# Decay levels of a gated recurrent layer on TensorE: fewer, larger groups of small matmuls, and narrower tiles for the last two masked levels

## The chip, the cores and the metric

The kernel runs on all 8 cores of one Trainium2 chip, each core on its own 128 positions of the sequence, with no exchange between cores. The metric is the device time in microseconds (us) of the slowest core. Before the change it is 481.48 us, the median of two runs (481.16 and 481.8).

## The reference

A decoder trunk of two layers over 1024 positions of width 1024. Layer A projects the normalized input into queries, forget gates, values, output gates and a memory query, and mixes them with a gated linear recurrence; layer B is sliding-window attention with sinks on a shared K/V. Both attend to 256 memory tokens too. What matters here is the recurrence of layer A (8 heads of 128) and the window scores of layer B:

```python
def step(state, xs):                        # one chunk, per head
    qc, kc, vc, lfc = xs                    # lfc: log of the forget gates
    cum = jnp.cumsum(lfc, axis=2)
    inter = jnp.einsum('bhtk,bhkv->bhtv', qc * jnp.exp(cum), state)
    diff = cum[:, :, :, None, :] - cum[:, :, None, :, :]
    decay = jnp.exp(jnp.where(causal[:, :, None], diff, -jnp.inf))
    scores = jnp.einsum('bhtsk,bhsk->bhts', qc[:, :, :, None, :] * decay, kc)
    intra = jnp.einsum('bhts,bhsv->bhtv', scores, vc)
...
scores = jnp.einsum('bnqhgd,bnkhd->bnhgqk', qb, k2) * (SWA_HEAD_DIM ** -0.5)   # window of 128
```

The decay sits inside the sum over the key channel, so a pair (query t, key s) needs q_t times exp(cum_t - cum_s) times k_s in each channel.

## The kernel before, in words

**Jobs.** Every large projection is a chain of 128x512 matmuls on TensorE over 8 or 12 blocks of 128 channels, three matmuls a block (high part by high part, high by low, low by high, lines 447 to 449 and 468 to 470), into one of four PSUM banks Z. ScalarE rounds each weight unit to its high part (`w_high`, line 911), VectorE makes the low part (`w_low`, line 1398), SyncE loads the raw units into 6, later 8, slots as TensorE frees them. `jobs(...)` takes a dictionary `between`: after block n of the loop it issues the small work listed under n. A job pair (two output tiles, six matmuls a block) is a stage such as v0, v1, mq, gm; `single` runs one tile, three matmuls a block. I write "v1 group 2, block 3" for such a place. The engines' orders are all written by hand: each engine executes its list in order, and a semaphore wait holds up all that stands behind it on that engine.

**Side work.** Small matmuls write to four other PSUM banks S. `begin(name)` takes the next bank in turn and waits until the one used four names earlier has been read.

**Levels.** The recurrence over a core's two windows of 128 positions is computed without a scan: for two batches b of four heads there are two "diagonal" products (`diagonal`, plain q by k, of which `diag` keeps t = s) and eight levels l. Level l handles the pairs that lie in one block of 2 times 2^l positions but in different halves of it; a level needs its own rescaled keys and queries. The chain of a level goes over four engines:

- VectorE, `dif(b, l)` (line 1544; 1537 for the last): differences of the running sums, into one of three buffers E2[l % 3]. It waits until TensorE has finished level l - 3.
- ScalarE, `level(b, l)` (lines 1023, 1024): the exponentials.
- GpSimd (lines 2048, 2049; 2044 for the last): times keys and queries; signals `s_hat`.
- TensorE, `level(b, l)` (line 590 on, through `tiles`, line 573 on, whose matmuls are line 578): the products of four heads into one bank.
- VectorE, `merge(b, l)` (line 1578; 1566 for the last): a predicated copy of the wanted entries into PT.

`tiles` computes only square blocks along the diagonal of each head's 128x128 product: 32x32 blocks for levels 0 to 4, 64x64 for level 5, whole 128x128 for levels 6 and 7. All operands are f32; the trace shows two matmul instructions for each call.

In batch 0 the level work lies in stage v0, in batch 1 in stage v1; the diagonals go out after block 0 of group 1, and each level alone at a block of its own (level 7 of batch 0 directly ahead of `state`, the 24 products of the past state, line 614, which trace as 48 instructions). `mix` (lines 631 to 634) then forms the outputs in stages f1 and mq. `w_low(16 + 8 * b, ...)` on VectorE stands ahead of the first merge.

**Scores.** In layer B `scores(ch, m)` (line 761) issues four matmuls of half a half's heads, in two banks; VectorE adds the window (`mask`), takes the maxima (`maxima`), and ScalarE the exponentials (`swa_exp`), after which it copies the turned memory query out of its bank.

Of the kernel before, what the change touches and what calls it, by code (L numbers as in the profile page):

```python
# [27 lines left out]
P = 128  # L28
# [26 lines left out]
TILE = 32  # L55
# [57 lines left out]
def build(nc, t):  # L113
    ctx = ExitStack()
    with ctx:
# [105 lines left out]
        MHI = at("MHI", A2, [P, KB, MT], F32R)  # L221
        MLO = at("MLO", A2 + 8, [P, KB, MT], F32R)
# [51 lines left out]
        s_side = sem("s_side")  # L274
# [133 lines left out]
        def _(pe):  # L408
# [157 lines left out]
            def kd_turn(h):  # L566
                def work():
                    for part, tbs in enumerate((range(4), range(4, PB))):
                        turn(("kd", h, part), [KP[h % 2][:, tb * P:(tb + 1) * P] for tb in tbs],
                             lambda: pe.wait_ge(s_kd, h + 1))  # L570
                return work

            def tiles(out, size, keys, queries):

                for i in range(4):
                    for first in range(0, P, size):
                        part = slice(first, first + size)
                        ins = mm(out[part, i * P + first:i * P + first + size], keys[:, i, part], queries[:, i, part],  # L578
                                 start=True, stop=True)
                return ins  # L580

# [8 lines left out]
            def level(b, l):  # L590
                def work():
                    e = E2[l % 3]
                    pe.wait_ge(s_hat, LEVELS * b + l + 1)
                    out = begin(("lv", b, l))
                    tiles(out, min(P, max(TILE, 2 << l)), e[:, 0], e[:, 1]).then_inc(s_side, 1)
                return work

            def turned_values(b):
                def work():
                    job_taken(pe, JOB[f"v{b}"] + TB - 1)  # L600
                    pe.wait_ge(s_flip, 1)
                    out = begin(("vr", b))
                    mm(out, flip[:, :], VW[:, 1, b * HALF:(b + 1) * HALF], start=True, stop=True).then_inc(s_side, 1)
                return work
# [14 lines left out]
            def mix(b, w):  # L619
                def work():  # L620
                    for tb in range(PB, TB):
                        job_taken(pe, JOB[f"v{b}"] + tb)
                    side_taken(pe, ("lv", b, LEVELS - 2), ("lv", b, LEVELS - 1), ("st", b))
                    if w:
                        side_taken(pe, ("vr", b))
                    pe.wait_ge(s_qc, b + 1)
                    out = begin(("o", b, w))
                    for i in range(4):
                        h = 4 * b + i
                        o = out[:, i * P:(i + 1) * P]  # L630
                        mm(o, PT[:, i, w, :], VW[:, w, h * P:(h + 1) * P], start=True, stop=False)
                        if w == 1:
                            mm(o, PT2[:, i, :], VW[:, 0, h * P:(h + 1) * P], start=False, stop=False)
                        ins = mm(o, T[:, 1, b, 1 - w, i, :], ST[:, i, :], start=False, stop=True)
                    ins.then_inc(s_side, 1)
                return work
# [3 lines left out]
            for b in range(2):  # L640
                f, v = f"f{b}", f"v{b}"
                for i in range(4 * b):
                    between = ({1: [turned_values(0)], 2: [mix(0, 0)], 5: [mix(0, 1)]}, {}, {2: [kd_turn(4)]}, {3: [kd_turn(5)]})[i]
                    head_job(f_job(4 + i, 0), UNIT[f], i * P, last=(i == 3), between=between)
                diagonals, levels = [diagonal(b, 0), diagonal(b, 1)], [[level(b, l)] for l in range(LEVELS)]
                steps = ({4: [kd_turn(6)]},
                         {0: diagonals, 3: [kd_turn(7)], 6: levels[0]},
                         {0: levels[1], 3: levels[2], 5: levels[3], 7: levels[4]},
                         {2: levels[5], 4: levels[6], 6: levels[7], 7: [state(1)]}) if b else (
                         {},  # L650
                         {0: diagonals, 3: levels[0], 4: [kd_turn(3)], 6: levels[1]},
                         {1: levels[2], 4: levels[3], 7: levels[4]},
                         {2: levels[5], 5: levels[6], 7: levels[7] + [state(0)]})
                for g in range(4):
                    jobs([(JOB[v] + tb, x_of(xhi, tb), x_of(xlo, tb)) for tb in (2 * g, 2 * g + 1)], UNIT[v], last=(g == 3),
                         between=steps[g])
# [55 lines left out]
            def pair(name, lhs_hi, lhs_lo, between, ready=None, ch=0, units=4, order=range(KB)):  # L712

                jobs([(JOB[name] + 2 * ch + w, win(lhs_hi, w), win(lhs_lo, w)) for w in range(2)], UNIT[name] + units * ch,
                     between=between, ready=ready, order=order)
# [2 lines left out]
                return parts[1][:, :, 2 * P:]  # L718

            xw = window_x(xhi), window_x(xlo)  # L720
            pair("mq", *xw, {0: [turned_values(1)], 1: [mix(1, 0)], 4: [mix(1, 1)]})
            pair("gm", *xw, {4: [mq_turn(0)], 5: [mq_turn(1)]})
            pair("mk0", MHI, MLO, {}, ready=lambda k: pe.wait_ge(s_mlo, k + 1))
            pair("mv0", MHI, MLO, {2: [km_turn(0, 0), km_turn(0, 1)], 4: [mem_scores(0, 0)], 5: [mem_scores(0, 1)],
# [74 lines left out]
            def single(name, ch, between, ready=None):  # L799

                jobs([(JOB[name] + ch, own(BHI), own(BLO))], UNIT[name] + 4 * ch, between=between, ready=ready)
# [2 lines left out]
            single("bq0", 0, {1: [h_turn(0, 0)], 2: [h_turn(0, 1)]}, ready=lambda k: pe.wait_ge(s_blo, k + 1))  # L804
            pair("kv", KHI, KLO, {}, ready=lambda k: side_taken(pe, ("h", 1, k // 4), ("h", 0, k // 4)))
            single("bq1", 0, {1: [bq_turn(0)], 3: [km_turn(1, 0)], 4: [km_turn(1, 1)], 7: [k_turn]})
            single("bmq", 0, {2: [s_(0, 0)], 5: [s_(0, 1)], 7: [bq_turn(1)]})
            pair("mv1", MHI, MLO, {0: [mqb_turn], 1: [s_(1, 0)], 3: [s_(1, 1)], 5: [p_(0, 0)], 6: [p_(0, 1)], 7: [mem_scores(2, 0)]})
            single("bg", 0, {0: [p_(0, 2)], 1: [p_(0, 3)], 2: [mem_scores(2, 1)], 4: [p_(1, 0)], 5: [p_(1, 1)], 6: [p_(1, 2)], 7: [p_(1, 3)]})
            single("bg", 1, {1: [mem_turn(2, 0)], 3: [mem_turn(2, 1)], 6: [swa_mix(0)]})  # L810
            single("bgm", 0, {0: [gb_turn(0)], 1: [swa_mix(1)], 3: [mem_mix(2)], 6: [gb_turn(1)]})
# [575 lines left out]
        def _(dve):  # L1387
# [234 lines left out]
            for b in range(2):  # L1622
# [61 lines left out]
                    q_scale(3)  # L1684
                decay_keys(4 * b + 3)
                dif(b, 1)
                diag(b, 0)
                diag(b, 1)
                dif(b, 2)
                w_low(16 + 8 * b, 18 + 8 * b)  # L1690
                for l in range(LEVELS):
                    merge(b, l)
                    if l + 3 < LEVELS:
                        dif(b, l + 3)
                    if l == 5:
                        carry(b)
                    if b == 0 and l == 1:
                        clamp(QE[:, 2, :], s_qe, 3, s_qclamp)
                        clamp(QE[:, 3, :], s_qe, 4, s_qclamp)
                    if b == 0 and l == 3:  # L1700
                        q_gate(2)
                        q_gate(3)
# [422 lines left out]
```

## Time and profile before

| | us |
|---|---|
| median of the two timed runs | 481.48 |
| profiled execution, its own time | 479.62 |
| its span, slowest core (core 1) | 477.7 |
| spans of the eight cores | 475.0 to 477.7 |
| TensorE busy in the span | 468.3 (98%) |
| VectorE, ScalarE, GpSimd busy | 342.1, 301.7, 60.9 |
| mean granted TensorE clock, by core | 0.997 to 0.999 |

The span runs from the first to the last instruction of one core; the profiled execution's own time is 1.9 us above it. Durations of matmuls in the trace overlap, as the engine is pipelined, so what a piece of TensorE work costs is read from the distance between starts and not from the duration column.

### The profile page before, as it was taken

To read this page: it belongs to the slowest core of one execution; us is meant where nothing else is said; L and a number is where in the kernel's file an instruction comes from. 1 tells how busy PE (TensorE), PEld (TensorE's weight loads), DVE (VectorE), ACT (ScalarE), POOL (GpSimd) and SP (SyncE) were. 2 spreads that over 40 slices of the span, in tenths; PEclk is the share of its full clock that TensorE was granted. 3 is DMA by queue.
4 is the path that set the end of the run, shared out by engine and by line. 5 is a ranking of instruction groups with operands and counts; after the bars stand their busy time and mean duration, and the time that the engine had idled before them with its cause. 6 is when DMAs were issued, how large, how long until landed. Compare 5 with 4: busy or idle time off the path is not lost.

```text
span 477.7 us, 7328 instructions; the slowest of 8 cores (475.0 to 477.7 us)
## 1 busy us (share of the span) xinstructions
PE 468.3 (98%) x2820; PEld 386.0 (81%) x2820; DVE 342.1 (72%) x529; ACT 301.7 (63%) x471; POOL 60.9 (13%) x39
## 2 busy tenths in 40 slices
PE   8999999999999999999999999999999999999995
PEld 8787899777888888887888888888878877787674
DVE  1588899989653565689444464668776997897795
ACT  2694878657433446473536595875577876679773
POOL 0000000196800000077900000000000000000000
PEclk9999999999999999999999999999999999999999
DMA  6971545200310004000345655535548778747981
GB/s 152 249 232 42 176 135 147 72 1 1 112 67 0 1 0 143 35 1 1 95 155 217 196 180 174 220 133 181 176 172 246 236 236 261 253 157 202 215 259 51
DMA packets 22517, 66.69 MB, mean 140 GB/s; under 512 B 4179, under 2 KB 4563, under 8 KB 22099
## 3 DMA queue, kind: packets, MB, share of 16 engines
q1 hardware_dynamic: 22483, 66.23, 44.7%
q8 instruction: 23, 0.38, 0.4%
q14 instruction: 11, 0.09, 0.1%
HBM read 65.69 MB, written 0.52 MB: 139 GB/s over the span
## 4 chain that ended last, share of the span: by engine, by line
PE 84%; DVE 7%; DMA 5%; ACT 2%; issue 2%; SPq 0%; DVEq 0%; ACTq 0%
PE Z L447 18%; PE Z L449 17%; PE Z L448 17%; PE S L425 4%; PE Z L468 3%; PE Z L470 3%; PE Z L469 3%; PE S L614 2%; DVE w_lo L1398 2%; PE S L578 2%; DMA x_raw<-in_x 2%; DMA w_raw<-in_b_out 2%; PE Z L527 1%; PE Z L530 1%; PE Z L535 1%
## 5 line engine op out<-in xcount | busy, mean ns | idle before, releaser
L1398 DVE TENSOR_TENSOR w_lo<-w_raw,w_hi 128x1024 fp32r<-128x1024 f32 x107 | 130.4, 1251 | 30.7 <-ACT w_hi L911 30.5
L911 ACT ACTIVATE w_hi<-w_raw 128x1024 fp32r<-128x1024 f32 x107 | 109.8, 1056 | 23.5 <-DMA w_raw<-in_a_in 8.2
L447 PE MATMUL Z<-w_hi,XS 128*128 128x512 f32 x192 | 78.8, 410 | 0.5 <-issue 0.5
L449 PE MATMUL Z<-w_hi,XS 128*128 128x512 f32 x192 | 75.1, 391 | 0.0
L448 PE MATMUL Z<-w_lo,XS 128*128 128x512 f32 x192 | 74.9, 390 | 0.0
L2048 POOL TENSOR_TENSOR E<-E,T 128x512 f32<-128x512 f32 x14 | 25.9, 1848 | 175.1 <-ACT E L1024 174.6
L447 PEld LDWEIGHTS Z<-w_hi,XS 128*128 128x128 f32 x192 | 36.1, 188 | 8.0 <-issue 1.1
L449 PEld LDWEIGHTS Z<-w_hi,XS 128*128 128x128 f32 x192 | 36.0, 188 | 7.8
L448 PEld LDWEIGHTS Z<-w_lo,XS 128*128 128x128 f32 x192 | 36.1, 188 | 6.6 <-issue 0.2
L468 PE MATMUL Z<-XS,w_hi 128*128 128x512 f32 x80 | 32.2, 402 | 0.0
L470 PE MATMUL Z<-XS,w_lo 128*128 128x512 f32 x80 | 31.2, 390 | 0.0
L469 PE MATMUL Z<-XS,w_hi 128*128 128x512 f32 x80 | 31.2, 390 | 0.0
L1544 DVE TENSOR_TENSOR E<-CW 128x512 f32<-128x512 f32 x28 | 26.5, 984 | 0.0
L447 PE MATMUL Z<-w_hi,MHI 128*128 128x512 f32 x64 | 26.2, 409 | 0.0
L449 PE MATMUL Z<-w_hi,MLO 128*128 128x512 f32 x64 | 25.0, 391 | 0.0
L448 PE MATMUL Z<-w_lo,MHI 128*128 128x512 f32 x64 | 25.0, 390 | 0.0
L2049 POOL TENSOR_TENSOR E<-E,T 128x512 f32<-128x512 f32 x14 | 24.8, 1771 | 0.0
L1023 ACT ACTIVATE E<-E 128x512 f32<-128x512 f32 x14 | 9.1, 651 | 24.3 <-DVE E L1544 24.3
L447 PE MATMUL Z<-w_hi,BHI 128*128 128x512 f32 x48 | 21.1, 439 | 0.0
L447 PE MATMUL Z<-w_hi,OHI 128*128 128x512 f32 x48 | 19.3, 403 | 0.6 <-DVE w_lo L1398 0.3
L554 PE MATMUL Z<-XS,w_hi 128*128 128x256 f32 x64 | 18.4, 288 | 0.6 <-DVE w_lo L1398 0.6
L449 PE MATMUL Z<-w_hi,BLO 128*128 128x512 f32 x48 | 18.9, 393 | 0.0
(309 smaller groups left out, 1001.8 us busy)
## 6 DMA issues: line engine op xcount, KB each, us to landing
w_raw<-in_a_in SPq DMA_DIRECT2D x39, 512.0 KB, 3.6
w_raw<-in_b_in SPq DMA_DIRECT2D x24, 512.0 KB, 4.9
w_raw<-in_mem_kv SPq DMA_DIRECT2D x16, 512.0 KB, 4.7
w_raw<-in_a_out SPq DMA_DIRECT2D x12, 512.0 KB, 3.3
w_raw<-in_b_out SPq DMA_DIRECT2D x16, 256.0 KB, 5.9
x_raw<-in_x SPq DMA_DIRECT2D x7, 512.0 KB, 15.1
w_raw<-in_kv SPq DMA_DIRECT2D x4, 512.0 KB, 4.8
w_raw<-in_b_out SPq DMA_DIRECT2D x4, 512.0 KB, 7.5
```

The source lines that it names most:

```text
L425: ins = nc.tensor.transpose(out[:, i * P:(i + 1) * P], b, ident[:, :])
L447: mm(bank(j), hi(k), wh, start=(n == 0), stop=False)
L448: mm(bank(j), hi(k), wl, start=False, stop=False)
L449: ins = mm(bank(j), lo(k), wh, start=False, stop=end)
L468: mm(bank(j + half), wh, xhi[half][:, k, :], start=(k == 0), stop=False)
L469: mm(bank(j + half), wh, xlo[half][:, k, :], start=False, stop=False)
L470: ins = mm(bank(j + half), wl, xhi[half][:, k, :], start=False, stop=(k == KB - 1))
L911: A(w_hi[slot(u)][:, :, :], w_raw[slot(u)][:, :, :], ACT.Copy).then_inc(s_w_hi, 1)
L1398: TT(w_lo[slot(u)][:, :, :], w_raw[slot(u)][:, :, :], w_hi[slot(u)][:, :, :].bitcast(F32), ALU.subtract)\
L1544: ins = TT(e, c[:, :, :, f, :], c[:, :, :, 1, 0:1].to_broadcast([P, 2, n, half]), ALU.subtract)
L2048: GT(e[:, :, 0, :], e[:, :, 0, :], first[:, :, 0, :], ALU.mult)
L2049: GT(e[:, :, 1, :], e[:, :, 1, :], second[:, :, 1, :], ALU.mult).then_inc(s_hat, 1)
```

## The change

Levels are issued two at a time: the diagonals with level 0, then 1 with 2, 3 with 4, 5 with 6, and level 7 with `state`, at 5 places of each batch. `tiles` gets an argument `across`: for levels 5 and 6 (halves of 32 and 64 positions) it computes only the blocks of keys in one half by queries in the other, so that level 5 takes four 32x32 tiles a head where it took two of 64x64, and level 6 two 64x64 tiles a head where it took one of 128x128. On VectorE `dif(b, 2)` moves ahead of the two `diag`, and `w_low(16 + 8 * b, ...)` behind `merge(b, 0)` and `dif(b, 3)`. The three `mix` that stand earliest move by one or two blocks. In layer B the two `scores` of a half are issued together, at block 3.

```diff
-            def tiles(out, size, keys, queries):
+            def tiles(out, size, keys, queries, across=0):
                 for i in range(4):
                     for first in range(0, P, size):
-                        part = slice(first, first + size)
-                        ins = mm(out[part, i * P + first:i * P + first + size], keys[:, i, part], queries[:, i, part],
+                        part, other = slice(first, first + size), slice(first ^ across, (first ^ across) + size)
+                        ins = mm(out[part, i * P + other.start:i * P + other.stop], keys[:, i, part], queries[:, i, other],
                                  start=True, stop=True)
...
-                    tiles(out, min(P, max(TILE, 2 << l)), e[:, 0], e[:, 1]).then_inc(s_side, 1)
+                    half = 1 << l
+                    across = half if TILE <= half < P else 0
+                    tiles(out, max(TILE, half), e[:, 0], e[:, 1], across).then_inc(s_side, 1)
...
-                    between = ({1: [turned_values(0)], 2: [mix(0, 0)], 5: [mix(0, 1)]}, {}, ...
+                    between = ({1: [turned_values(0)], 3: [mix(0, 0)], 5: [mix(0, 1)]}, {}, ...
                 steps = ({4: [kd_turn(6)]},
-                         {0: diagonals, 3: [kd_turn(7)], 6: levels[0]},
-                         {0: levels[1], 3: levels[2], 5: levels[3], 7: levels[4]},
-                         {2: levels[5], 4: levels[6], 6: levels[7], 7: [state(1)]}) if b else (
+                         {3: [kd_turn(7)], 6: diagonals + levels[0]},
+                         {3: levels[1] + levels[2]},
+                         {0: levels[3] + levels[4], 5: levels[5] + levels[6], 7: levels[7] + [state(1)]}) if b else (
                          {},
-                         {0: diagonals, 3: levels[0], 4: [kd_turn(3)], 6: levels[1]},
-                         {1: levels[2], 4: levels[3], 7: levels[4]},
-                         {2: levels[5], 5: levels[6], 7: levels[7] + [state(0)]})
+                         {3: diagonals + levels[0], 4: [kd_turn(3)]},
+                         {1: levels[1] + levels[2], 7: levels[3] + levels[4]},
+                         {5: levels[5] + levels[6], 7: levels[7] + [state(0)]})
...
-            pair("mq", *xw, {0: [turned_values(1)], 1: [mix(1, 0)], 4: [mix(1, 1)]})
+            pair("mq", *xw, {0: [turned_values(1)], 3: [mix(1, 0)], 6: [mix(1, 1)]})
...
-            single("bmq", 0, {2: [s_(0, 0)], 5: [s_(0, 1)], 7: [bq_turn(1)]})
-            pair("mv1", MHI, MLO, {0: [mqb_turn], 1: [s_(1, 0)], 3: [s_(1, 1)], 5: [p_(0, 0)], ...
+            single("bmq", 0, {3: [s_(0, 0), s_(0, 1)], 7: [bq_turn(1)]})
+            pair("mv1", MHI, MLO, {0: [mqb_turn], 3: [s_(1, 0), s_(1, 1)], 5: [p_(0, 0)], ...
...                                                                   (VectorE)
                 dif(b, 1)
+                dif(b, 2)
                 diag(b, 0)
                 diag(b, 1)
-                dif(b, 2)
-                w_low(16 + 8 * b, 18 + 8 * b)
                 for l in range(LEVELS):
                     merge(b, l)
                     if l + 3 < LEVELS:
                         dif(b, l + 3)
+                    if l == 0:
+                        w_low(16 + 8 * b, 18 + 8 * b)
```

## Rows read from the trace of the kernel before

**Rows 1.** The page, busy time of TensorE: busy us (share of the span), instructions.
```profile
PE 468.3 (98%) x2820; PEld 386.0 (81%) x2820; DVE 342.1 (72%) x529; ACT 301.7 (63%) x471; POOL 60.9 (13%) x39
```

**Rows 2.** Waits of TensorE, whole span: total us, times, longest.
```profile
PE Z L447 <- issue: 0.8, 2, 0.5
```

**Rows 3.** TensorE in order of time, diagonals of batch 0: start us, us, line, work.
```profile
94.88 0.40 PE L449 MATMUL Z<-w_hi,XS 128*128 128x512 f32 x1
95.20 0.76 PE L578 MATMUL S<-T 128*32 128x32 f32 x64
...
96.23 0.39 PE L448 MATMUL Z<-w_lo,XS 128*128 128x512 f32 x1
```

**Rows 4.** TensorE in order of time, level 0 of batch 0.
```profile
99.89 0.39 PE L449 MATMUL Z<-w_hi,XS 128*128 128x512 f32 x1
100.21 0.46 PE L578 MATMUL S<-E 128*32 128x32 f32 x32
...
100.93 0.39 PE L448 MATMUL Z<-w_lo,XS 128*128 128x512 f32 x1
```

**Rows 5.** TensorE in order of time, on both sides of level 5 of batch 0.
```profile
124.03 0.39 PE L449 MATMUL Z<-w_hi,XS 128*128 128x512 f32 x1
...
125.30 0.39 PE L448 MATMUL Z<-w_lo,XS 128*128 128x512 f32 x1
```

**Rows 6.** TensorE in order of time, on both sides of level 6 of batch 0.
```profile
128.95 0.39 PE L449 MATMUL Z<-w_hi,XS 128*128 128x512 f32 x1
...
130.30 0.40 PE L448 MATMUL Z<-w_lo,XS 128*128 128x512 f32 x1
```

**Rows 7.** The chain of waits, the state's products: start us, us, what.
```profile
133.85 5.36 PE S L614 x48
```

**Rows 8.** TensorE in order of time, one group of window scores.
```profile
403.58 0.40 PE L449 MATMUL Z<-w_hi,BLO 128*128 128x512 f32 x1
403.90 1.13 PE L761 MATMUL S<-KTS,QT 64*128 64x256 f32 x8
...
405.31 0.39 PE L448 MATMUL Z<-w_lo,BHI 128*128 128x512 f32 x1
```

**Rows 9.** VectorE in order of time, batch 1: merges and differences.
```profile
217.42 1.30 DVE L1544 TENSOR_TENSOR E<-CW 128x512 f32<-128x512 f32 x2
218.65 0.74 DVE L1578 COPY_PREDICATED PT<-level_mask,S 128x256 f32<-128x256 uint8 x1
...
222.10 0.43 DVE L1578 COPY_PREDICATED PT<-level_mask,S 128x256 f32<-128x256 uint8 x1
...
226.16 2.80 DVE L1544 TENSOR_TENSOR E<-CW 128x512 f32<-128x512 f32 x2
```

**Rows 10.** ScalarE in order of time, batch 1, the exponentials of level 6.
```profile
228.99 0.64 ACT L1023 ACTIVATE E<-E 128x512 f32<-128x512 f32 x1 [2.25 <-DVE E L1544]
229.53 0.62 ACT L1024 ACTIVATE E<-E 128x512 f32<-128x512 f32 x1
```

**Rows 11.** GpSimd in order of time, batch 1, the multiplications of level 4.
```profile
223.44 1.57 POOL L2048 TENSOR_TENSOR E<-E,T 128x512 f32<-128x512 f32 x1
224.97 1.75 POOL L2049 TENSOR_TENSOR E<-E,T 128x512 f32<-128x512 f32 x1
```

**Rows 12.** VectorE in order of time, stage gm: weight units 30 and 31.
```profile
262.20 2.36 DVE L1398 TENSOR_TENSOR w_lo<-w_raw,w_hi 128x1024 fp32r<-128x1024 f32 x2 [1.66 <-ACT w_hi L911]
```

**Rows 13.** TensorE in order of time, stage gm, first matmul of block 4.
```profile
267.94 0.39 PE L447 MATMUL Z<-w_hi,XS 128*128 128x512 f32 x1
```

**Rows 14.** VectorE in order of time, stage mv1: weight units 81 and 82.
```profile
412.40 2.35 DVE L1398 TENSOR_TENSOR w_lo<-w_raw,w_hi 128x1024 fp32r<-128x1024 f32 x2
```

**Rows 15.** TensorE in order of time, stage mv1: first matmul of block 2, fourth score group.
```profile
414.62 0.50 PE L447 MATMUL Z<-w_hi,MHI 128*128 128x512 f32 x1
...
417.57 1.14 PE L761 MATMUL S<-KTS,QT 64*128 64x256 f32 x8
```

**Rows 16.** ScalarE in order of time: the copy of the turned memory query.
```profile
416.60 0.58 ACT L1170 ACTIVATE MQB<-S 128x512 f32<-128x512 f32 x1
```

More of the change, by code:

```diff
@@ L642, in _ @@
                 for i in range(4 * b):
-                    between = ({1: [turned_values(0)], 2: [mix(0, 0)], 5: [mix(0, 1)]}, {}, {2: [kd_turn(4)]}, {3: [kd_turn(5)]})[i]
+                    between = ({1: [turned_values(0)], 3: [mix(0, 0)], 5: [mix(0, 1)]}, {}, {2: [kd_turn(4)]}, {3: [kd_turn(5)]})[i]
                     head_job(f_job(4 + i, 0), UNIT[f], i * P, last=(i == 3), between=between)
@@ L806, in _ @@
             single("bq1", 0, {1: [bq_turn(0)], 3: [km_turn(1, 0)], 4: [km_turn(1, 1)], 7: [k_turn]})
-            single("bmq", 0, {2: [s_(0, 0)], 5: [s_(0, 1)], 7: [bq_turn(1)]})
-            pair("mv1", MHI, MLO, {0: [mqb_turn], 1: [s_(1, 0)], 3: [s_(1, 1)], 5: [p_(0, 0)], 6: [p_(0, 1)], 7: [mem_scores(2, 0)]})
+            single("bmq", 0, {3: [s_(0, 0), s_(0, 1)], 7: [bq_turn(1)]})
+            pair("mv1", MHI, MLO, {0: [mqb_turn], 3: [s_(1, 0), s_(1, 1)], 5: [p_(0, 0)], 6: [p_(0, 1)], 7: [mem_scores(2, 0)]})
             single("bg", 0, {0: [p_(0, 2)], 1: [p_(0, 3)], 2: [mem_scores(2, 1)], 4: [p_(1, 0)], 5: [p_(1, 1)], 6: [p_(1, 2)], 7: [p_(1, 3)]})
```

## The prediction, made before the changed kernel ran

> **What bounds the kernel now.** I read the page's busy times first: TensorE is busy for 98% of the span, no other engine for more than 72% [rows 1]. Then its waits: even the largest in the middle of the kernel add up to 0.8 us [rows 2]. So TensorE's own stream sets the end, and an edit is worth what it takes out of that stream, as long as nothing it waits for comes later. Third, since durations overlap, I read the stream by the distance between starts. Between the diagonals and level 0 there are 16 undisturbed steps from 96.23 to 99.89 us, 0.229 us each [rows 3, 4].
>
> **What a group of small matmuls costs.** I take the start of the last large matmul ahead of it, the start of the second behind it, and subtract two steps (0.458):
> - 32 instructions of a 32-wide level: 100.93 - 99.89 - 0.458 = 0.58 us [rows 4].
> - 64 of them (the two diagonals, two banks, two waits, one place): 96.23 - 94.88 - 0.458 = 0.89 us [rows 3].
>
> The second 32 therefore cost 0.31 us, 10 ns each, and 0.58 - 0.31 = 0.27 us is paid once for leaving the large matmuls and coming back. That fixed part is what pairing removes. The same reading gives:
> - level 5, 16 instructions of 64 wide: 125.30 - 124.03 - 0.458 = 0.81; without the fixed part 0.54, 34 ns each [rows 5].
> - level 6, 8 of 128 wide: 130.30 - 128.95 - 0.458 = 0.89 [rows 6]. In the state's run one 128-wide instruction takes 5.36 / 48 = 0.112, times 8 = 0.89 [rows 7]; full-width groups have no fixed part. So nothing is gained where level 7 and the state join in batch 1.
>
> **The change, part by part, on TensorE.**
> 1. Diagonals with level 0, levels 1 with 2, 3 with 4: one fixed part less each, 3 x 0.27 = 0.81 us a batch, 1.62 in both.
> 2. Levels 5 and 6: 0.81 + 0.89 = 1.70 us now. Afterwards one fixed part, level 5 as 32 narrow instructions (0.31), level 6 as 16 of 64 wide (0.54): 1.12. Gain 0.58 a batch, 1.16 in both. No row shows tiles whose columns come from elsewhere than their rows; the rows of the diagonal tiles are the nearest and I take their price, since stationary width and moving length are equal. The bounds are no gain in width (1.70 - 0.27 = 1.43 for the pair, gain 0.27), and 0.85 if the pair's own fixed part vanished too.
> 3. Scores: a group costs 405.31 - 403.58 - 0.458 = 1.27 us for 8 instructions [rows 8]. The rows show no pair of them, so the fixed part is bounded: 0 as for full width, and at most 1.27 - 8 x 0.112 = 0.37, if instructions of twice the length of rows 7 run two at a time on the two halves of the rows. It looks like rows 4 on both sides (0.32 before the first, 0.34 after the return), so I take 0.27, twice: 0.54.
>
> The sum is 1.62 + 1.16 + 0.54 = **3.3 us** of TensorE time. Moving the three mixes changes no count.
>
> Where level 5's narrow tiles meet level 6's wider ones within a pair, the rows show no such meeting; I take no price, and a full fixed part (0.27, twice) as the bound. The Trainium skill (TensorEngine Tiling, Key Properties) says that changing the tiling mode drains the engine, which by the fixed part of rows 4 would make the sum 2.8 instead of 3.3. A second rule there (TensorEngine Tiling, Instruction Overhead) speaks against cutting level 5 finer: about 60 cycles for each matmul however short, which as an estimate is 25 ns; rows 3 and 4 show 10 ns for each 32-wide instruction, so here the measurement decides against it.
>
> **What the moves delay.** Each engine's list is fixed, so I follow every level from its release (level l - 3 done on TensorE) to its products. The links: merge 1.1 us for levels 0 and 1 (two copies 0.55 apart), 0.7 after that; the difference 1.3 us while GpSimd rests, 2.8 while it multiplies; exponentials 0.54 + 0.62 = 1.2; multiplications 1.53 + 1.75 = 3.3 [rows 9 to 11]. That makes 6.5 to 8.0 us for level 6, 6.9 to 8.4 for level 4.
> - Batch 0: from levels 1+2 to 3+4, and from there to 5+6, six blocks of six steps lie (8.2 us), with 0.3 before and 0.3 after for the partner levels: 8.8 us. It holds, by 0.4 to 2.3 us.
> - Batch 1: five blocks each (6.9 us) and the same 0.6, plus some 0.2 for going back and forth: 7.7 us. Level 4 and level 6 are late by up to 0.7 or early by up to 1.2. Level 5 is released a level earlier than it need be, and level 7 has two blocks more, 2.7 us, against a last multiplication of about 2.9.
> - The diagonals' `diag` on VectorE now waits for TensorE three or six blocks later. Queued behind it are merge(0), dif(3) and w_low of two units; dif(2) was moved ahead of it, so levels 0 to 2 don't wait, and those units serve the stage after this one. Free: cover of many blocks. GpSimd also gets an idle VectorE beside it for level 0.
> - mix(1, 1) two blocks later (2.7 us) holds ScalarE's o_copy and, behind it, w_high(30) and VectorE's w_low(30). That unit would be ready at 262.20 + 1.2 + 2.7 = 266.1, block 4 of gm asks for it at 267.94 [rows 12, 13]: 1.8 us to spare. SyncE's loads are released by TensorE's own jobs and shift with it.
> - Scores of half 1 at block 3: the maxima of half 0 stand ahead of w_low(81), which came at 412.40 + 1.2 = 413.6, one us ahead of its use at 414.62 [rows 14, 15]. That use moves forward by the group that stood ahead of it (1.3 us) and by a fixed part, while the maxima gain 0.4 from the earlier second scores: a wait of 0.1 to 0.3. The fourth score group needs the bank of the memory query, whose copy ends at 416.60 + 0.58 = 417.2, already only 0.4 ahead of 417.57 [rows 15, 16]; afterwards both come some 0.5 earlier, a tie. The second maxima then run 0.6 later against VectorE's list; the weight units behind them have about as much to spare.
>
> I charge 0.3 us in all for these: 0.1 to 0.2 in batch 1, the rest in mv1. Bounds are 0 and 2.2 (0.7 twice in batch 1, 0.8 around the scores). The result is 3.3 - 0.3 = 3.0 us less.
>
> The profiled execution took 479.62 us, 1.9 under the median of 481.48, for a span of 477.7. The sum is a difference inside that span, so I take it off both: 476.6 by that execution, and 481.5 - 3.0 = **478.5 us** as the forecast of the median.
>
> **The rivals.**
> - **Forecast: pairing pays, waits are small.** For it: TensorE has no gaps to fill, and rows 3 show a pair at the price I use. Its own range goes from 3.3 + 0.5 to 3.3 - 1.2 us of gain, 477.6 to 479.4. Chance 0.60.
> - **The fixed part belongs to each level, not each place.** Then a second wait and bank in the pair cost as much as a return, and only narrower tiles pay, (1.70 - 0.54 - 0.31 - 0.54) x 2 = 0.6 us: 480.9. Against it speak the diagonals. The skill's rule on the drain is a part of it, at the 32-to-64 meeting alone. Chance 0.10.
> - **Levels 4 and 6 of batch 1 come late.** TensorE waits 0.7 at two places and 0.8 near the scores: 481.5 - 3.3 + 2.2 = 480.4. For it speaks that all differences of rows 9 that fall beside a multiplication take 2.8; against it that the one of level 4 is mostly free of it. Chance 0.18.
> - **The supply chain sets the pace: slower.** Place: the two five-block gaps of batch 1. If VectorE still has the preceding difference in hand when the release comes (another 2.8 us at each), the chain takes up to 10.8 and TensorE waits 2.6 to 3.1 at both, some 5.5 us against 3.3 gained: 483.7. It decides once the chain takes over 9.4 us from release to use, and then nothing of TensorE's time is left to gain in this stage. Against it: by the links above VectorE is idle when level 1 and level 3 finish. Chance 0.07.
> - **More than I count**, if the fixed part of the scores is 0.37 and no wait arises, or the switch itself is dearer than the two steps show: 4 to 5 us, 477.0. Chance 0.05.
>
> **The numbers.** The range 477.0 to 480.9 holds the forecast, the late levels and the edge of the second rival; beyond it lie the slower case and the tails. A measurement here can tell about 2%, 9.6 us, from no change. No case comes near that in either direction: faster 0.02, within 0.96, slower 0.02, the small chances for something I have not seen.
>
> **What would show it.** In the changed trace: the 23 places of levels and scores on TensorE become 12; the start-to-start reading of the diagonals with level 0 should be near 1.2 us, of levels 1+2 near 0.89, of 5+6 near 1.12, of two scores near 2.3. TensorE's idle time before line 578 should be under 0.3 us in all; if it names GpSimd, the third or fourth rival is right, at levels 4 and 6 of batch 1. Idle time before line 447 named for w_lo near 413 us would be the wait in mv1. If the stream gains 3 us and the end doesn't, the tail, where gates and weight units of the last projection meet, has taken it back, and I would be wrong in holding that all shifts with TensorE.

## The result, and the profile after

The changed kernel takes **477.49 us** (median of 11 executions), the kernel before 479.92 (10). The ratio is 0.9933, 95% interval 0.9916 to 0.995: 3.2 us less, 2.4 to 4.0. Forecast were 3.0 less and 478.5. Three of the 11 executions ran with a die at a lower clock; without them the median is 477.08, and the ratio and all the medians further down leave such executions out. The profiled execution took 476.77 us for a span of 475.0, against 479.62 for 477.7.

The page of the changed kernel, busy times, and then its chain by engine (the chain of work that ended last):

```profile
PE 465.4 (98%) x2868; PEld 385.2 (81%) x2868; DVE 335.8 (71%) x529; ACT 300.0 (63%) x471; POOL 56.8 (12%) x39
...
PE 74%; DVE 12%; DMA 5%; ACT 4%; issue 2%; SPq 2%; DVEq 0%; ACTq 0%
```

TensorE is still busy for 98% and lost 2.9 us [rows 1], although it has 48 instructions more. The chain now passes through VectorE and ScalarE in mv1 and bg as well, where the two waits below stand; before, TensorE held 84% of it and VectorE 7%. TensorE's stream in order of time, first diagonals with level 0 of batch 0, then levels 5 with 6, then two groups of scores:

```profile
99.25 0.39 PE L449 MATMUL Z<-w_hi,XS 128*128 128x512 f32 x1
99.57 0.76 PE L578 MATMUL S<-T 128*32 128x32 f32 x64
100.18 0.46 PE L578 MATMUL S<-E 128*32 128x32 f32 x32
100.57 0.50 PE L447 MATMUL Z<-w_hi,XS 128*128 128x512 f32 x1
100.90 0.40 PE L448 MATMUL Z<-w_lo,XS 128*128 128x512 f32 x1
...
127.46 0.39 PE L449 MATMUL Z<-w_hi,XS 128*128 128x512 f32 x1
127.78 1.07 PE L578 MATMUL S<-E 128*32 128x32 f32 x48
...
129.12 0.40 PE L448 MATMUL Z<-w_lo,XS 128*128 128x512 f32 x1
...
401.54 0.39 PE L449 MATMUL Z<-w_hi,BLO 128*128 128x512 f32 x1
401.86 2.00 PE L763 MATMUL S<-KTS,QT 64*128 64x256 f32 x16
...
404.13 0.40 PE L448 MATMUL Z<-w_lo,BHI 128*128 128x512 f32 x1
```

Read as in the prediction (start of the last large matmul ahead to start of the second behind, less two steps, here 0.454 us), the first place costs 100.90 - 99.25 - 0.454 = 1.20 us. All places read in this way, before and after:

| place | before, us | after, us | predicted after |
|---|---|---|---|
| diagonals, level 0 | 0.90 + 0.59 | 1.20 | 1.2 |
| levels 1, 2 | 0.60 + 0.59 | 0.90 | 0.89 |
| levels 3, 4 | 0.59 + 0.60 | 0.90 | 0.89 |
| levels 5, 6 | 0.82 + 0.90 | 1.21 | 1.12 |
| levels, a batch | 5.59 | 4.21 | 1.39 less |
| two groups of scores | 1.28 + 1.27 | 2.14 | 2.3 |
| level 7 and state, batch 1 | 0.90 + 5.37 | 6.26 | no gain |

The stream thus shrinks by 2 x 1.38 + 2 x 0.42 = 3.6 us. Two new waits give back 0.79. The first is at block 2 of mv1, in TensorE's order of time of the slowest core:

```profile
410.12 0.40 PE L449 MATMUL Z<-w_hi,MLO 128*128 128x512 f32 x1
410.63 0.49 PE L447 MATMUL Z<-w_hi,MHI 128*128 128x512 f32 x1
410.97 0.39 PE L448 MATMUL Z<-w_lo,MHI 128*128 128x512 f32 x1
```

The first two starts lie 0.51 us apart where a step is 0.23, so 0.28 us is waited, though the second row carries no bracket. The step after the wait is longer too, 0.34, as it is after a group of small matmuls. Read to the second matmul behind it, as the places are, the wait costs 410.97 - 410.12 - 0.454 = 0.40. The chain of waits of the same kernel names what was late (start us, us, what):

```profile
409.45 1.14 DVE w_lo L1400
410.63 0.49 PE Z L447
```

The second wait stands in stage bg, ahead of the turn of the window probabilities. TensorE, then ScalarE, in order of time; the bracket is the idle time and its releaser:

```profile
427.95 0.40 PE L449 MATMUL Z<-w_hi,BLO 128*128 128x512 f32 x1
428.54 0.63 PE L425 MATMUL S<-ident,SM 128*128 128x128 f32 x4 [0.19 <-ACT PMB L1180]
...
429.24 0.39 PE L448 MATMUL Z<-w_lo,BHI 128*128 128x512 f32 x1
...
425.29 1.05 ACT L913 ACTIVATE w_hi<-w_raw 128x1024 fp32r<-128x1024 f32 x1
426.24 1.25 ACT L1164 ACTIVATE VM<-Z,mr 128x512 f32<-128x512 f32 x2
427.39 0.46 ACT L1180 ACTIVATE PMB<-S,mmax 128x256 f32<-128x256 f32 x1
...
427.83 0.47 ACT L1180 ACTIVATE PMB<-S,mmax 128x256 f32<-128x256 f32 x1
```

The turn needs the PSUM bank that holds memory scores until mem_exp(2, 0) (L1180) has read them, and on ScalarE this stands behind the window exponentials, a weight unit and two copies of VM. From 427.95 to 428.54 lie 0.59 us where a step is 0.23, so 0.36 is waited, more than the bracket's 0.19. Read to the second large matmul behind, this turn costs 429.24 - 427.95 - 0.454 = 0.84, and the next one, which waits for nothing, 0.45: 0.39 for the wait.

**Stages by landmarks.** The time until the second turn of decayed keys (that of head 1) spreads over 71.6 to 75.7 us between all cores and kernels, more than the whole gain; in the changed kernel alone it is 71.7 to 73.9. Behind it most cores agree (in the second stretch within 0.11 us), so I compare distances between landmarks of TensorE's stream, medians of 8 cores:

| kernel | keys (head 1) to turned values 0 | to turned values 1 | first MQ turn to first GB turn | whole stretch, keys to GB turn |
|---|---|---|---|---|
| before | 68.21 | 105.81 | 174.89 | 370.72 |
| after | 66.75 | 104.36 | 174.75 | 367.63 |
| difference | -1.46 | -1.45 | -0.14 | -3.09 |

Batch 0, batch 1 and the scores lie in these three stretches. The prices and waits above give 3.6 - 0.79 = 2.8 of the 3.09: 1.38 of 1.45 in each batch and 0.05 of 0.14 in the third stretch. Where the other 0.3 comes from stays open. The third stretch is the least certain: with unchanged scores (e1, below) it was 174.62, 0.27 under the kernel before. Its cores differ by one wait for a weight unit near 352 us, which in the kernel before is 0.46 us on core 0 and none on core 7, and in the changed kernel 0.77 and none.

### The profile page after: what moved, and what is told of

Read it like the earlier page. It is cut to its first block, busy times and chain, and to the rows that moved or that the text cites. A ratio compares the mean times of both kernels' runs of the same rounds, so it can differ in the third digit from the quotient of the medians.

```text
span 475.0 us, 7424 instructions; the slowest of 8 cores (471.9 to 475.0 us)
## 1 busy us (share of the span) xinstructions
PE 465.4 (98%) x2868; PEld 385.2 (81%) x2868; DVE 335.8 (71%) x529; ACT 300.0 (63%) x471; POOL 56.8 (12%) x39
## 4 chain that ended last, share of the span: by engine, by line
PE 74%; DVE 12%; DMA 5%; ACT 4%; issue 2%; SPq 2%; DVEq 0%; ACTq 0%
PE Z L447 17%; PE Z L449 16%; PE Z L448 16%; DMA x_raw<-in_x 4%; PE S L425 3%; DVE w_lo L1400 3%; PE Z L468 3%; PE Z L470 3%; PE Z L469 3%; PE S L616 2%; PE S L578 2%; DMA w_raw<-in_b_out 2%; DVE SQ L1417 1%; DVE SM L1916 1%; DVE smax L1922 1%
## 5 line engine op out<-in xcount | busy, mean ns | idle before, releaser
L2051 POOL TENSOR_TENSOR E<-E,T 128x512 f32<-128x512 f32 x14 | 25.3, 1807 | 178.5 <-ACT E L1026 178.4
L1580 DVE COPY_PREDICATED PT<-level_mask,S 128x256 f32<-128x256 uint8 x28 | 13.2, 532 | 14.2 <-issue 14.0
L2052 POOL TENSOR_TENSOR E<-E,T 128x512 f32<-128x512 f32 x14 | 21.7, 1553 | 0.0
```

The costliest lines, as they stand in the source:

```text
L2051: GT(e[:, :, 0, :], e[:, :, 0, :], first[:, :, 0, :], ALU.mult)
L2052: GT(e[:, :, 1, :], e[:, :, 1, :], second[:, :, 1, :], ALU.mult).then_inc(s_hat, 1)
```

## The experiments

The times stand beside those of the kernel before, run together with them: 479.60 us for e1 to e4, 479.43 for e5 to e7 and e10, 480.05 for e9 and e11 to e13. Times of one execution say little about a microsecond; there the stretches carry the argument. "Stretch" is the last column of the table above.

**e1: the narrow tiles alone**, in the kernel before, every level at its old place.

```diff
-tiles(out, min(P, max(TILE, 2 << l)), e[:, 0], e[:, 1])
+tiles(out, max(TILE, half), e[:, 0], e[:, 1], across)
```

> The kernel before with only the new tiles of levels 5 and 6, every level still at a place of its own. Read start to start with two steps taken off, a lone 32-wide level costs 0.59 us before and a lone 64-wide one 0.82. Theory A (the fixed part belongs to a place with narrow tiles, 0.29 us, and the instructions cost 10 ns at 32 wide, 33 ns at 64 wide): level 5 falls from 0.82 to 0.59, level 6 from 0.90 to 0.82, 0.6 us in both batches together, and no wait appears. If so, the pair of levels 5 and 6 in the changed kernel (1.21) holds 1.21 - (0.59 + 0.82 - 0.29) = 0.09 us for the meeting of two tile sizes. Rival B (taking the columns from the other half has a price of its own): level 5 above 0.65 and level 6 at or above 0.90, no gain, and then the pair's surplus is not the meeting.

478.45 us (one execution); the two stretches of the batches are 0.32 and 0.30 us shorter than before. On one of the eight cores level 3 of batch 1 waited 0.4 us for GpSimd, which I had not expected. TensorE in order of time, batch 1, level 5 and level 6:

```profile
231.07 0.39 PE L449 MATMUL Z<-w_hi,XS 128*128 128x512 f32 x1
231.38 0.46 PE L578 MATMUL S<-E 128*32 128x32 f32 x32
232.11 0.39 PE L448 MATMUL Z<-w_lo,XS 128*128 128x512 f32 x1
...
234.40 0.39 PE L449 MATMUL Z<-w_hi,XS 128*128 128x512 f32 x1
234.72 0.69 PE L578 MATMUL S<-E 128*64 128x64 f32 x16
235.67 0.39 PE L448 MATMUL Z<-w_lo,XS 128*128 128x512 f32 x1
```

Level 5 costs 232.11 - 231.07 - 0.454 = 0.59, the price of every other 32-wide level, so columns from elsewhere than the rows cost nothing extra. Level 6 costs 0.82 for 0.90. Cutting finer therefore saves 0.23 + 0.08 = 0.31 a batch. As a pair they would cost 0.59 + 0.82 - 0.28 = 1.13; they cost 1.21, so 0.08 is the meeting of the two widths.

**e2: the levels alone**: the changed kernel with the four groups of scores at their old blocks.

```diff
-single("bmq", 0, {3: [s_(0, 0), s_(0, 1)], 7: ...})
+single("bmq", 0, {2: [s_(0, 0)], 5: [s_(0, 1)], 7: ...})
```

> The changed kernel with the four score groups as they were before, so levels in pairs and narrower tiles alone. Theory A (TensorE's stream sets the end and the level part is worth 2.76 us of it, 1.38 a batch, as the changed trace shows): 2.7 to 2.8 us below the kernel before, ratio 0.994, and no wait of TensorE on the window scores' stage; the whole change then gains only 0.2 us more than this. Rival B (something behind the levels takes part of their gain back, the tail or the loads): under 2 us, ratio above 0.996.

476.69 us, ratio 0.9928 (0.9906 to 0.9949); stretch 3.24 less. Of this 2.90 lies in the two batches (1.46 and 1.44) and 0.30 in the third stretch, where this kernel is the same as the one before, so the levels are worth 2.9. The whole gain is the levels'.

**e3: the scores alone**, the reverse: the kernel before with its scores paired.

> The kernel before with only the window scores of a half in one group. Theory A (pairing saves 0.42 us a half on TensorE, 0.84, and two new waits, 0.28 at block 2 of mv1 for the low part of unit 81 and 0.39 in bg for a PSUM bank of the memory scores, take 0.67 back): the time falls by 0.2 us, ratio 0.9996, same within the interval, with both waits in the trace. Rival B (those waits came from the levels' earlier finish and not from the scores): no such waits, 0.84 us less, ratio 0.998.

479.64 us, ratio 0.9996 (0.9985 to 1.0007); stretch 0.07 less. The pair costs 2.14 as in the changed kernel, and both waits are there without any change of the levels. By the prices the scores' 0.84 less 0.79 of waits leaves 0.05, and the third stretch shows nothing (174.90 for 174.89).

**e4: prices by width**: the changed kernel with levels 1 and 2 cut 128 wide, 3 and 4 cut 64 wide (the wider tiles hold zeros beside the blocks, as level 6's did).

```diff
-tiles(out, max(TILE, half), ...)
+size = P if l in (1, 2) else 2 * TILE if l in (3, 4) else max(TILE, half)
+tiles(out, size, ...)
```

> The changed kernel, with levels 1 and 2 as whole 128x128 products and levels 3 and 4 as 64x64 tiles along the diagonal: wider than needed, same results, to read prices off pairs. Theory A (fixed part 0.29 us for a place with narrow tiles whatever their width, none at full width): levels 1+2 cost 2 x 0.90 = 1.8 us a pair (0.90 before), levels 3+4 cost 0.29 + 2 x 0.53 = 1.35. Rival B (the fixed part depends on the shape and is 0.42 at 64 wide, as two score groups in one showed, with 25 ns an instruction): levels 3+4 cost 0.42 + 2 x 0.40 = 1.22. Both: the whole run is 2.5 to 2.7 us longer than the changed kernel; if full width had a fixed part too, levels 1+2 would be below 1.65.

479.04 us (one execution); the stretch is 2.8 us longer than in the changed kernel. TensorE in order of time, levels 1 with 2 of batch 0, then 3 with 4 of batch 1:

```profile
109.47 0.39 PE L449 MATMUL Z<-w_hi,XS 128*128 128x512 f32 x1
109.69 1.95 PE L578 MATMUL S<-E 128*128 128x128 f32 x16
111.71 0.40 PE L448 MATMUL Z<-w_lo,XS 128*128 128x512 f32 x1
...
227.82 0.39 PE L449 MATMUL Z<-w_hi,XS 128*128 128x512 f32 x1
228.14 1.15 PE L578 MATMUL S<-E 128*64 128x64 f32 x32
229.56 0.39 PE L448 MATMUL Z<-w_lo,XS 128*128 128x512 f32 x1
```

At full width the pair costs 1.79, twice 0.90: no fixed part. At 64 wide it costs 1.28, where one level costs 0.82 (above): 0.46 more a level, 29 ns an instruction, and a fixed part of 0.36. This lies between the two values expected for it, since the fixed part itself grows with the width.

**e5: levels 5 with 6 of batch 1 two blocks earlier** (block 3 in place of 5), to see what the supply has left.

> The changed kernel with levels 5+6 of batch 1 at block 3 of v1 group 3 in place of block 5, two blocks (2.7 us) sooner after their release by levels 3+4. In the changed trace GpSimd finishes level 6 at 233.10 us and TensorE reaches it at about 233.85, 0.75 to spare. Theory A (the supply chain has a fixed length of some 7.3 us from release to use and the five blocks cover it just so): TensorE waits 2.7 - 0.75 = 2.0 us in front of level 6, none at level 7, and the run is 2.0 us longer than the changed kernel, so 0.7 to 1.0 us below the kernel before. Rival B (the chain has more room, its engines were merely early on no one's account): under 0.8 us of wait.

478.72 us (one execution). TensorE, level 6:

```profile
232.21 0.69 PE L578 MATMUL S<-E 128*64 128x64 f32 x16 [1.82 <-POOL E L2052]
```

Two blocks are 2.75 us, of which 1.94 came back as a longer second stretch (median of the cores; 106.30 against 104.36). So level 6 has some 0.8 us to spare in the changed kernel, and the supply chain that was to make it slower doesn't arise. On three cores (3, 5 and 6, the slowest) the wait had a second cost: soon after it the granted clock fell (0.55 on core 3 from 232.5 to 236 us, steps of 0.43 us, the 1.2 GHz level), and their second stretch is 1.6 longer again.

**e6: VectorE's order left as before**: dif(b, 2) behind the diagonals, the two weight units ahead of merge(0), all else as changed.

```diff
 dif(b, 1)
-dif(b, 2)
 diag(b, 0)
 diag(b, 1)
+dif(b, 2)
+w_low(16 + 8 * b, 18 + 8 * b)
 for l in range(LEVELS):
```

> The changed kernel with VectorE's old order: the two diag ahead of dif(2), and the low parts of two weight units ahead of merge(0). Theory A (the diagonals now go out six blocks later in batch 1, and what stands behind diag on VectorE comes late): level 2 and level 4 of batch 1 miss their places by 0 to 1.1 and 0.5 to 1 us, batch 0 by nothing, so 1 to 2 us longer than the changed kernel, 1 to 2 us below the kernel before, with waits for GpSimd ahead of the level matmuls. Rival B (the reordering was not needed, TensorE's places are far enough apart): no wait, 2.8 us below the kernel before.

481.16 us, ratio 1.0042 (1.0026 to 1.0058): **slower than before**, and 4.6 us of stretch over the changed kernel, where I had expected 1 to 2 (0.5 of it in batch 0, where I had expected nothing). VectorE, then ScalarE, then TensorE in order of time, batch 1, core 1:

```profile
212.34 1.28 DVE L1546 TENSOR_TENSOR E<-CW 128x512 f32<-128x512 f32 x2
...
215.80 3.68 DVE L1400 TENSOR_TENSOR w_lo<-w_raw,w_hi 128x1024 fp32r<-128x1024 f32 x2 [2.17 <-ACT w_hi L913]
...
222.88 2.40 DVE L1546 TENSOR_TENSOR E<-CW 128x512 f32<-128x512 f32 x2
...
214.72 2.00 ACT L913 ACTIVATE w_hi<-w_raw 128x1024 fp32r<-128x1024 f32 x2
...
225.31 0.63 ACT L1025 ACTIVATE E<-E 128x512 f32<-128x512 f32 x1 [2.29 <-DVE E L1546]
226.36 1.25 ACT L1014 ACTIVATE VP<-Z,rt 128x512 f32<-128x512 f32 x2
...
227.71 0.47 PE L447 MATMUL Z<-w_hi,XS 128*128 128x512 f32 x1 [2.65 <-ACT VP L1014]
```

Read it from the first row down. dif(2) comes at 212.34, so the exponentials of level 2 and w_high behind them end at 216.7; w_low waits for them with VectorE idle and then takes 3.68 beside GpSimd. merge(0), dif(3) and merge(1) queue behind it, and dif(4) starts at 222.88, against 219.75 in the changed kernel. Level 4's exponentials keep v_copy (L1014) behind them on ScalarE, and v_copy frees the PSUM banks that TensorE needs for its next group: 2.65 us at one point. Level 4 itself is hardly late: the place of levels 3 and 4 costs 1.17 for 0.90. That makes 3.2 us for batch 1 on cores 1 and 2. On the six others it is 4.3, because their clock fell behind the same wait. TensorE on core 3 in order of time, and a row of busy times of that core from 226.5 to 229 us, in which the third number from the end is TensorE's granted clock, 0.52, the 1.2 GHz level:

```profile
227.93 0.63 PE L447 MATMUL Z<-w_hi,XS 128*128 128x512 f32 x1
228.36 0.63 PE L448 MATMUL Z<-w_lo,XS 128*128 128x512 f32 x1
...
226.50:229.00 2.50, 2.45 (x6) 1.79 (x6) 0.96 (x1) 1.15 (x2) 2.38 (x3) 0.52 0.00 0
```

A step is 0.43 us there in place of 0.23. The same rows in the changed kernel:

```profile
219.75 1.58 DVE L1546 TENSOR_TENSOR E<-CW 128x512 f32<-128x512 f32 x2
...
221.37 0.63 ACT L1025 ACTIVATE E<-E 128x512 f32<-128x512 f32 x1 [4.63 <-DVE E L1546]
222.43 1.25 ACT L1014 ACTIVATE VP<-Z,rt 128x512 f32<-128x512 f32 x2
```

**e11 and e12: each half of the old order.** Only dif(2) behind the diagonals; then only the weight units ahead of merge(0).

> Half of the old VectorE order: dif(2) behind the two diag, but the low parts of the two weight units stay behind merge(0) and dif(3). I read the stretch between the two state runs, 105.7 us in the changed kernel and 110.0 in the one with the full old order. Theory A (the two moves work together: a late dif(2) holds ScalarE's high parts of the units, and only a w_low ahead of merge(0) lets that reach dif(3) and dif(4)): 105.7 to 106.2 us. Rival B (dif(2) alone carries the 4.3 us): 109 us or more.

479.78 us (one execution). From the state's run of batch 0 to that of batch 1, the measure of these expectations, it took 107.29 us against 105.72 in the changed kernel: +1.57, above the range of theory A and far below B. TensorE's waits hold this new one (total us, times, longest):

```profile
PE Z L447 <- ACT VP L1014: 1.2, 1, 1.2
```

> The other half: the low parts of the two units ahead of merge(0), dif(2) ahead of the diag as in the changed kernel. ScalarE has the high parts by 212.1 us, VectorE can make the low ones from 211.9 on, up to 3.7 us of them, so dif(3) and dif(4) come some 2 us later than in the changed kernel, which has 0.5 to 0.7 to spare. Theory A: 106.5 to 107.5 us between the state runs, the wait at the start of v1 group 3 (copies behind the exponentials of level 4 on ScalarE). Rival B (w_low alone carries it): 109 us or more. If both halves stay under 107, the 4.3 us come from the two together.

478.14 us (one execution), 106.33 by the same measure, +0.61, less than the 106.5 expected at least. Together the halves cost +4.32 (110.04), alone 1.57 + 0.61 = 2.18. Of the 2.1 between them 1.1 is the lower clock of six cores in e6, which neither half shows; on e6's cores 1 and 2 the two together cost 3.2. For the rest a likely reason is that w_low must wait for w_high only where the exponentials of a late dif(2) stand ahead of that; with each alone, one of the two links is missing. I read this from e6's rows and didn't test it further.

**e9: the mixes at their old blocks** (f1: 3 to 2; mq: 3 and 6 to 1 and 4).

> The changed kernel with the three mixes at their old blocks (f1 block 2, mq blocks 1 and 4). Theory A (moving them was free, and so is moving them back): the stretch between the two state runs stays at 105.7 us, no wait of TensorE ahead of a mix. Rival B (the later level places push the last merges and the decayed queries so far that a mix at its old block waits): GpSimd's second T multiplication of batch 1 ends at 239.8 us in the changed trace and mq block 1 ends at about 247.5, of batch 0 with less room but still 5 us, so I expect no wait.

478.66 us, one execution, in which the slowest core reached the keys of head 1 only at 75.7 us, 1.8 later than that of the changed kernel, ahead of all that differs. The stretch is 367.51 against 367.63 of the changed kernel, the second stretch 104.36 in both. Moving the mixes is free, and so is leaving them.

**e7 and e10: taking the two waits away**: w_low(81) ahead of the first maxima, the copy of the turned memory query ahead of swa_exp(0), mem_exp(2, 0) ahead of the copies of VM.

```diff
+w_low(81, 82)
 maxima(0)
-w_low(81, 83)
+w_low(82, 83)
```

> The changed kernel with three moves around the window scores: VectorE makes the low part of unit 81 ahead of the maxima of half 0; ScalarE copies the turned memory query ahead of the exponentials of half 0, and takes the exponentials of the memory scores ahead of the two value copies. Theory A (the 0.28 us wait at block 2 of mv1 and the 0.39 us at the seventh turned probability tile are orders of VectorE and ScalarE alone): both waits go, 0.6 to 0.7 us below the changed kernel, ratio to the kernel before 0.992. Rival B (the end is set by the gates and the weight units of the last projection, which depend on TensorE only in part): the waits go but the time stays within 0.2 us of the changed kernel, the gain turning up as a longer wait ahead of the last projection.

476.32 us, ratio 0.994 (0.9923 to 0.9957), beside the changed kernel once more:

> The changed kernel itself, as the mark for the others of this chip: 2.8 us below the kernel before, ratio 0.994. No theory differs here.

476.51 us, ratio 0.9939 (0.9922 to 0.9955). Both waits are gone, and the third stretch falls from 174.62 to 174.20, 0.4 of 0.79. What is missing shows on core 3 in bgm, VectorE and then TensorE:

```profile
441.02 1.22 DVE L1400 TENSOR_TENSOR w_lo<-w_raw,w_hi 128x1024 fp32r<-128x1024 f32 x1
...
441.95 0.40 PE L449 MATMUL Z<-w_hi,BLO 128*128 128x512 f32 x1
442.39 0.47 PE L447 MATMUL Z<-w_hi,BHI 128*128 128x512 f32 x1
442.70 0.40 PE L448 MATMUL Z<-w_lo,BHI 128*128 128x512 f32 x1
```

The later VectorE work did not shift, so the next weight unit is late instead: 442.70 - 441.95 - 0.454 = 0.30, on every core. In the time of the whole kernel the two cannot be told apart: 0.2 us, where theory A had 0.6 to 0.7.

**e13: three places a batch**: e7 with diagonals and levels 0, 1; levels 2 to 4; levels 5 to 7 with the state, and the weight units behind dif(7).

```diff
-{3: diagonals + levels[0], 4: [kd_turn(3)]},
-{1: levels[1] + levels[2], 7: levels[3] + levels[4]},
-{5: levels[5] + levels[6], 7: levels[7] + [state(0)]})
+{4: [kd_turn(3)], 7: diagonals + levels[0] + levels[1]},
+{6: levels[2] + levels[3] + levels[4]},
+{7: levels[5] + levels[6] + levels[7] + [state(0)]})
```

> The changed kernel with the three moves around the window scores, and with the levels at three places a batch in place of five: diagonals with 0 and 1 (block 7 of group 1), 2 to 4 (block 6 of group 2), 5 to 7 with the state (block 7 of group 3); the low parts of two weight units behind dif(7). Theory A (a place costs 0.28 to 0.36 us and the supply of three levels takes some 11.8 us from release to use, which nine blocks of 12.3 us cover): one narrow place less a batch, 105.4 us between the two state runs against 105.7 and 0.3 more in batch 0; with the scores' 0.5 the run is 1.1 us below the changed kernel, ratio to the kernel before 0.992. Rival B (the supply of three levels in a row does not fit): waits of TensorE for GpSimd of 1 to 3 us a batch and a time at or above that of the changed kernel.

476.41 us, ratio 0.9925 (0.9904 to 0.9945). The stretch is 366.76, the shortest of all: 3.96 under before, 0.8 to 0.9 under the changed kernel's two profiles. The intervals overlap with the changed kernel's, so by time it is not shown to be faster than that. TensorE, last place of batch 0:

```profile
130.39 0.39 PE L449 MATMUL Z<-w_hi,XS 128*128 128x512 f32 x1
130.71 2.16 PE L578 MATMUL S<-E 128*32 128x32 f32 x56
132.71 5.52 PE L616 MATMUL S<-VP,KDT 128*128 128x128 f32 x48
138.30 0.40 PE L469 MATMUL Z<-XS,w_hi 128*128 128x512 f32 x1
```

138.30 - 130.39 - 0.454 = 7.46, within 0.01 the 6.26 of level 7 with the state and the 1.21 of levels 5 with 6. Narrow tiles that run into the state's full-width products pay as much as if they ran into the large matmuls. The three other pairs became two places. In batch 1 this saved one fixed part, 0.27 by the places and 0.24 in the second stretch. In batch 0, where I had expected 0.3 as well, the first stretch is 0.06 shorter only: the place of levels 2 to 4 costs 1.4 to 1.5 us there, against 1.2 to 1.3 in batch 1, so something in it waits.

## Where the prediction held, and the steps that failed

**The steps that failed.** The last one first: the 3.0 us were taken off 481.48, the median of two executions, and ten executions give 479.92. That term was 1.6 too high, so the forecast of 478.5 lies 1.4 above the 477.08 of the changed kernel. Beside the 479.92 it stands for a gain of 1.4 only, where 3.2 came. From the profiled execution the forecast was 476.6, which is nearer. The statement that a measurement here tells only 2% from no change was wrong in the same way: the interval is 0.17% wide to each side and excludes no change, so 0.96 for "within" said nothing about whether the kernel gets faster. Inside the sum two more steps failed, the fixed part of the scores (0.27 a pair, measured 0.42) and the waits (0.3 in all, measured 0.79, half of them by a path that I had not followed).

**The sum** is close in part by luck. The stretch shows 3.09 less, the spans 2.7, the ratio 3.2, for 3.0 predicted. By the measured prices it should have been 3.6 - 0.8 = 2.8 in place of 3.3 - 0.3: too little gain for the scores and too little wait stood against each other, and 0.3 of the stretch has no price.

**The fixed part is paid by the place, not by the level** (the forecast's mechanism): shown. Three pairs a batch save 0.29 each, e4 finds no fixed part at full width, and e2 gives 2.90 us in the two batches against 1.62 + 1.16 predicted.

**Levels 5 with 6.** The bounds were right, the size a little off: 1.21 for 1.12. Three terms were off and partly cancelled: the 64-wide instruction takes 29 ns, not 34; the fixed part at 64 is 0.36, not 0.27; and the meeting of the widths, priced at nothing, costs 0.08 to 0.16. The first two have one cause: rows 5 and 6 gave one equation for two unknowns, and I put the 32-wide fixed part into it. A cost where the widths meet exists, at 0.3 to 0.6 of the 0.27 that I gave as its bound. The Trainium skill (TensorEngine Tiling (Array Packing), Key Properties) says that changing the tiling mode drains the engine; the trace agrees that something is paid there, 0.08 to 0.16 us. By the Trainium skill's rule (TensorEngine Tiling (Array Packing), Instruction Overhead) of about 60 cycles for each matmul, as an estimate 25 ns, level 5 in 32 pieces would have cost more than in 16. The measurement decides against it: e1 shows it 0.23 us cheaper, at 10 ns a piece.

**Scores.** The fixed part was mis-sized, 0.42 for 0.27, and above my bound of 0.37. The bound came from rows 7 at 0.112 us an instruction; the second eight take 2.14 - 1.28 = 0.86, 0.108 each.

**Waits in mv1 and bg.** I charged 0.3 in all, 0.1 to 0.2 of it in batch 1 and the rest here; 0.79 came, which ate nearly all of the scores' 0.84. The w_low(81) wait is where it was put, 0.28 at its start and 0.40 with the longer step behind it. The tie at the fourth group's bank showed no wait. The missed step is the rotation of the small PSUM banks: the scores moved, so the turns of probabilities took over another bank, and I didn't follow that bank to mem_exp(2, 0) and to what stands ahead of it on ScalarE.

**Waits in batch 1.** I charged 0.1 to 0.2; the slowest core has none, and e5 shows 0.8 us of margin at level 6 where the estimate was -0.7 to +1.2. The differences of levels 4 and 6 ran in 1.58 and 2.26 us, where I had put up to 2.8; that less GpSimd work lay beside them is my reading and was not tested.

**"Free: cover of many blocks"**, said of VectorE's moved wait, was true of the kernel as changed but gave the wrong reason. The cover comes from the reordering: with the old order the change is slower than before by 2 us (e6). The chain I followed ended at the levels' products. It left out v_copy, which stands behind level 4's exponentials on ScalarE and holds TensorE's banks; by that way a late difference reaches TensorE before any late level does. This is a real case on the slower side, reached by another path than the one I had put there (levels 4 and 6 late, 9.4 us), and it holds a cost that I had nowhere: the lower clock behind a long wait.

**"More than I count"** named 4 to 5 us of gain from terms that give only 3.3 + 0.2. **The mixes** are free, as said.

## What to carry to other kernels

Price a group of small matmuls by the distance between the large ones' starts around it, and measure the fixed part at each tile width by itself: here it was paid once for each group of narrow tiles, whether large matmuls or the state's full-width products stood behind it. Read a wait in the same way; the brackets show only part of it. When work is paired on the bounding engine, follow three things on the others: what queues behind a wait in their lists, which copy behind that queue frees a PSUM bank, and which buffer the moved work now takes over. A part of a change whose gain is no larger than the waits it may cause should be tried alone: here the scores' pairing was worth nothing measurable, and 0.4 us of its stretch once a few instructions elsewhere had changed places. And the smaller the gain, the more executions of the kernel before a forecast in time needs.

## What the runs showed of the hardware

- Leaving full width and coming back costs 0.28 us with 32-wide tiles, 0.36 with 64-wide ones, 0.42 with score tiles of 64 rows, and nothing for 128x128. 32-wide instructions follow one another at 10 ns, 64-wide at 29, 128-wide at 112.
- VectorE's two-part difference takes 1.28 us alone (the first row of the old order's VectorE) and 2.40 with GpSimd at work (its third); two weight units take 3.68 us beside GpSimd (the row at 215.80), against 2.35 in mv1 [rows 14]. From before to after VectorE's and GpSimd's busy times fell by 6.3 and 4.1 us with the same counts [rows 1]; I put this down to less overlap of the two and didn't test it. The Trainium skill (SBUF — State Buffer, Who interferes with whom) says that a VectorE operation with both inputs in SBUF contends with GpSimd's reads; the trace agrees, by the 1.28 and the 2.40 us.
- TensorE's granted clock was 0.996 to 1.000 on all eight cores of the profiled execution of the changed kernel, the 2.4 GHz level, at 98% busy.
- A wait of TensorE can cost more than its length. The step after it took 0.34 us where an undisturbed one takes 0.23. After 2.65 us of idling (e6) six of eight cores ran for some 2.5 us with steps of 0.43 us, the 1.2 GHz level, which cost them 1.1 us; after 1.8 us (e5) three of eight did, for 1.6 us; after 1.2 us (e11) none did.
